# A transformer block on eight cores: transfer window, own tokens by exclusive or, small transfers rearranged

**Profiler page.** One profiled execution on the slowest core, in us unless ns is written; L12 is line 12 of the kernel. 1 busy time (PEld: TensorE's weight loads), 2 busy tenths in 40 slices (PEclk: granted clock), 3 DMA queues, 4 the chain that ended last, 5 costly groups with the idle time before them and its releaser, 6 DMA issues.

```text
span 782.2 us, 7953 instructions; the slowest of 8 cores (776.3 to 782.2 us)
## 1 busy us (share of the span) xinstructions
PE 678.5 (87%) x2808; PEld 527.3 (67%) x2808; DVE 637.8 (82%) x667; ACT 439.2 (56%) x615; POOL 34.2 (4%) x35
## 2 busy tenths in 40 slices
PE   4329998889699899878889968999999999997887
PEld 2318876666576687655767756887777777775666
DVE  1749979868989987866998798988788888887786
ACT  5524224246822353166767758876776767765545
POOL 1000000000000000010000000110101111000000
PEclk9758887778789999999999998999999999999799
DMA  8999999999999999999999999999999999999995
GB/s 251 342 324 321 334 344 339 340 336 336 345 341 341 333 340 333 348 334 342 339 340 339 339 333 337 341 338 338 333 345 340 340 332 342 339 343 328 300 320 196
DMA packets 36221, 258.63 MB, mean 331 GB/s; under 512 B 4043, under 2 KB 4299, under 8 KB 4949
## 3 DMA queue, kind: packets, MB, share of 16 engines
q1 hardware_dynamic: 35892, 256.55, 97.1%
q10 hardware_dynamic: 290, 1.58, 0.6%
HBM read 257.59 MB, written 0.52 MB: 330 GB/s over the span
## 4 chain that ended last, share of the span: by engine, by line
DMA 83%; DVE 8%; ACT 3%; PE 3%; SPq 1%; issue 1%; ACTq 0%
DMA raw<-in_stream 81%; DVE raw L858 5%; DVE w_lo L843 2%; DMA span<-in_span 2%; ACT w_hi L491 1%; ACT xhat L512 1%; PE bank L1205 1%; PE bank L1206 1%; PE bank L1198 1%; ACT h_hi L516 0%; SPq L404 0%; DVE k_nat L949 0%; ACT sq L533 0%; SPq L428 0%; ACT L732 0%
## 5 line engine op out<-in xcount | busy, mean ns | idle before, releaser
L843 DVE TENSOR_TENSOR w_lo<-raw,w_hi 128x1024 fp32r<-128x1024 f32 x290 | 348.6, 1244 | 80.7 <-ACT w_hi L491 77.5
L491 ACT ACTIVATE w_hi<-raw 128x1024 fp32r<-128x1024 f32 x290 | 293.8, 1053 | 166.5 <-DMA raw<-in_stream 141.7
L1175 PE MATMUL bank<-w_hi,h_hi 128*128 128x512 f32 x608 | 259.1, 426 | 73.6 <-DVE w_lo L843 63.2
L1177 PE MATMUL bank<-w_lo,h_hi 128*128 128x512 f32 x608 | 250.9, 413 | 0.0
L1176 PE MATMUL bank<-w_hi,h_lo 128*128 128x512 f32 x608 | 250.9, 413 | 0.0
L858 DVE SCALAR_TENSOR_TENSOR raw<-raw,c_row 128x2048 f32<-128x2048 f32 x88 | 199.6, 2286 | 14.2 <-DMA raw<-in_stream 13.7
L1175 PEld LDWEIGHTS bank<-w_hi,h_hi 128*128 128x128 f32 x608 | 122.9, 202 | 118.3 <-DVE w_lo L843 70.6
L1177 PEld LDWEIGHTS bank<-w_lo,h_hi 128*128 128x128 f32 x608 | 123.0, 202 | 27.3
L1176 PEld LDWEIGHTS bank<-w_hi,h_lo 128*128 128x128 f32 x608 | 123.2, 203 | 23.6
L1175 PE MATMUL bank<-w_hi,ff_hi 128*128 128x512 f32 x100 | 42.5, 425 | 8.1 <-DVE w_lo L843 7.9
L512 ACT ACTIVATE xhat<-xhat,mod,a 128x512 f32<-128x512 f32 x16 | 12.2, 808 | 65.9 <-DVE a L877 65.9
(11 more groups left out here) (162 smaller groups left out, 527.8 us busy)
## 6 DMA issues: line engine op xcount, KB each, us to landing
raw<-in_stream SPq DMA_DIRECT2D x239, 1024.0 KB, 12.4
x_tok<-in_x SPq DMA_DIRECT2D x4, 1024.0 KB, 11.7
x<-in_x_own ACTq DMA_DIRECT2D x1, 1024.0 KB, 16.1
raw<-in_stream SPq DMA_DIRECT2D x2, 512.0 KB, 7.5
ws<-in_w_s_t ACTq DMA_DIRECT2D x1, 512.0 KB, 10.4
out<-y SPq DMA_DIRECT2D x2, 256.0 KB, 4.9
vecs<-in_vecs SPq DMA_DIRECT2D x1, 65.0 KB, 20.1
wf_raw<-in_w_f SPq DMA_DIRECT2D x1, 64.0 KB
```

Source lines behind the costliest of these rows:

```text
L491: act.activation(w_hi[:, half % HALVES, :, :], raw[:, SLOT[s][hf], part:part + 2, :], ACT.Copy).then_inc(w_rounded, 1)
L843: dve.tensor_tensor(w_lo[:, SLOT[s][hf], part:part + 2, :], raw[:, SLOT[s][hf], part:part + 2, :], w_hi[:, half % HALVES, :, :].bitcast(F3 ...
L1175: pe.matmul(dst, lhsT=hi, rhs=wh, start=start, stop=False)
L1177: return pe.matmul(dst, lhsT=hi, rhs=wl, start=False, stop=stop)
```

**Timings so far.**

- time, median of 3 runs: 780.83 us
- the profiled execution: its time, and the span of its slowest core: 784.13 us, 782.2 us
- spans of the eight cores: 776.3 to 782.2 us
- busy: TensorE, VectorE, ScalarE: 87%, 82%, 56%
- bytes moved by the core's DMA engines: 258.63 MB, mean 331 GB/s
- queue of the stream, share of the 16 DMA engines' span: 97.1%
- chain that ended last: DMA, VectorE, ScalarE, TensorE: 83%, 8%, 3%, 3%
- SyncE's issue of c's row, its first one: 0.81 to 1.16 us
- own tokens (x_own): one issue of 1024.0 KB on ScalarE's queue

**Reference program.**

```python
mod = silu(c) @ w_ada + b_ada
shift1, scale1, gate1, shift2, scale2, gate2 = split(mod, 6)
h = rms_norm(x, g_mix) * (1 + scale1) + shift1
q, k, v, f_logit, u, vg = split(h @ w_in)          # 8 heads of 128, gMLP width 1024
attn = forgetting_attention(rms_norm(q), rms_norm(k), v, f_logit)
sgu = gelu(u) * (tril(w_s) @ layer_norm(gelu(vg)) + b_s)
x = x + gate1 * (concat(attn, sgu) @ w_out)
h2 = rms_norm(x, g_ffn) * (1 + scale2) + shift2
x = x + gate2 * (square(relu(h2 @ w_ff1)) @ w_ff2)
```

**Patch.** Six edits. The window is four for every unit. Of the own tokens only the first half is loaded into x1; the other half is made on VectorE: all rows of the fourth token block (which are the core's own tokens in their original column order) have their two column halves combined by exclusive or, before they are normed, and that is later combined with the loaded half, which leaves the other one, bit for bit. The rounding of the forget gate's weights on ScalarE moves from ahead of the first weight unit to behind unit KV 3, and the VectorE work on it from scale1 unit 4 to scale1 unit 14. c's row is issued by ScalarE, not by SyncE. The last 512 columns of y are added in two parts of 256, and the second part is stored by ScalarE.

```diff
 def window(p):
-    return 4 if p < len(PLAN) - 12 else 3
+    return 4
...
+        _, x_mixed = over(("under_mixed", [P, D - HALF], F32), ("x_mixed", [P, HALF], I32))
...
         def _(sp):
-            sp.dma_start(c_one[:, :], c_in).then_inc(c_loaded, 16)
             for b in range(NB):
...
+                first, end = Y_PARTS[n][0]
                 sp.wait_ge(y_ready, n + 1)
-                sp.dma_start(out[:, N * n:N * (n + 1)], y[:, n, :]).then_inc(y_stored, 16)
-            sp.wait_ge(y_stored, 32)
+                sp.dma_start(out[:, N * n + first:N * n + end], y[:, n, first:end]).then_inc(y_stored, 16)
+            sp.wait_ge(y_stored, 48)
...
+            act.dma_start(c_one[:, :], c_in).then_inc(c_loaded, 16)
             act.wait_ge(consts_made, CONSTS)
...
-            act.wait_ge(small_loaded, 64)
-            act.activation(wf[:, :, 0:H], wf_raw[:, :, :], ACT.Copy).then_inc(wf_rounded, 1)
-
             for s, unit in enumerate(PLAN):
...
+                if (name, u) == ("KV", 3):
+                    act.wait_ge(small_loaded, 64)
+                    act.activation(wf[:, :, 0:H], wf_raw[:, :, :], ACT.Copy).then_inc(wf_rounded, 1)
...
-                    act.dma_start(x1[:, :], x_own).then_inc(x_own_loaded, 16)
+                    act.dma_start(x1[:, 0:HALF], x_own[:, 0:HALF]).then_inc(x_own_loaded, 16)
...
+            first, end = Y_PARTS[1][1]
+            act.wait_ge(y_ready, 3)
+            act.dma_start(out[:, N + first:N + end], y[:, 1, first:end]).then_inc(y_stored, 16)
...
+            def mix_halves():
+
+                dve.wait_ge(x_loaded[NB - 1], 16)
+                dve.wait_ge(c_spread, 4)
+                dve.tensor_tensor(x_mixed[:, :], x_tok[:, NB - 1, 0:HALF].bitcast(I32), x_tok[:, NB - 1, HALF:D].bitcast(I32),
+                                  ALU.bitwise_xor).then_inc(x_halves_mixed, 1)
+
+            def other_half():
+
+                dve.wait_ge(x_own_loaded, 16)
+                dve.wait_ge(x_halves_mixed, 1)
+                dve.tensor_tensor(x1[:, HALF:D].bitcast(I32), x_mixed[:, :], x1[:, 0:HALF].bitcast(I32),
+                                  ALU.bitwise_xor).then_inc(x_other_made, 1)
...
-                dve.tensor_tensor(y[:, n, :], y[:, n, :], x1[:, at], ALU.add).then_inc(y_ready, 1)
+                for first, end in Y_PARTS[n]:
+                    dve.tensor_tensor(y[:, n, first:end], y[:, n, first:end], x1[:, N * n + first:N * n + end],
+                                      ALU.add).then_inc(y_ready, 1)
...
             for b in range(NB):
+                if b == NB - 1:
+                    mix_halves()
                 x_norm(b)
...
-                    if (m, t) == ("scale1", KU):
+                    if (m, t) == ("scale1", KC - 2):
...
+                if at == ("VG1", 3, 0):
+                    other_half()
```

More of the change, by code:

```diff
@@ L19 @@
 F32R = mybir.dt.float32r
+I32 = mybir.dt.int32
 BF16 = mybir.dt.bfloat16
@@ L161, in halves_done @@
     return 2 * (W_OF[name, u] + 1)
+Y_PARTS = (((0, N),), ((0, N // 2), (N // 2, N)))
 FINE = tuple(range(2 * FFK // KU - 7, 2 * FFK // KU))
 def window(p):
-    return 4 if p < len(PLAN) - 12 else 3
+    return 4
 def occupant(p, hf):
@@ L349, in block_program @@
         x_own_loaded = sem("x_own_loaded")
+        x_halves_mixed = sem("x_halves_mixed")
+        x_other_made = sem("x_other_made")
         gate_added = sem("gate_added")
@@ L1015, in x1_of @@
                 dve.wait_ge(x_own_loaded, 16)
+                dve.wait_ge(x_other_made, 1)
                 dve.tensor_tensor(x1_hat[:, at], bank[n][:, :], gate1_row[:, at], ALU.mult).then_inc(mix_scaled, 1)
```

**After the run.** The edit hardly moved the run time (-0.31%).

The changed kernel takes 778.43 us (median of 6 runs, 777.41 to 779.11), the kernel before 780.55 us in runs beside it (779.86 to 782.18): a ratio of 0.9969 with a 95% interval of 0.9954 to 0.9984. The forecast was 777.0 us, in a range of 774.8 to 779.8. The profiled execution took 778.52 us, with spans of 772.0 to 776.6 us over the cores. The profiled execution of the kernel before, at 784.13 us, lay 3.6 us above that kernel's own median. The two traces therefore differ by more than the two kernels do, and what follows leans on several cores and on further runs.

The account below looks back on a forecast made before the run. The prediction took the weight stream as the bound and summed 1.5 + 1.0 + 2.0 + 0.1 = 4.6 us of gain, cut to 3.8 for gaps reopening elsewhere. It forecast 777.0 us, between 774.8 and 779.8 in 8 of 10 cases.

Parts of the forecast that it names:

- The stream of weights is the bound, and a closed gap shortens the run nearly one for one.: Weight stream, DMA engines always busy at 339 GB/s from 500 to 600 us: fewer bytes or closed gaps shorten the run.
- The start, 1.0 us for the moved rounding and the earlier first issue: At the start: moving ScalarE's gate rounding gains up to 1 us, SyncE starts tokens 0.4 us earlier; 1.0 us counted together.
- Half of the own tokens not loaded, 1.5 us at the stream's rate: Own tokens' load: 0.52 MB less at 339 GB/s saves 1.5 us; exclusive ors fall where the stream sets the pace.
- The end, 3.2 us of closed gaps less 1.2 us for later landings: Stream from 725 us on: window of four gains 2.1 and 1.1 us, less 1.2 us for later, closer landings; leaves 2.0.
- the term taken back: At the end: 1.2 us deducted because with four under way units land later and the last ones closer together.
- The last columns in two parts, 0.1 us: Final store of y: its first part starts 0.3 us earlier, the second ends as before; 0.1 us gained.
- The allowance of 0.8 us for gains that come back elsewhere: Whole kernel: closed gaps partly reopen elsewhere, ring and engines being nearly full, so 3.8 us taken from the 4.6 summed.
- The rival, TensorE behind units that land bunched, 782 us: At the end: bunched final units, TensorE at low clock, 4 to 5 us more behind the stream; 782 us, no own chance.

**Why the prediction was right in the whole and wrong in its parts.**

The main cause of the measured gain is the rounding of the forget gate's weights, which no longer stands ahead of the first weight unit on ScalarE. Alone it took the kernel from 781.85 to 780.01 us (ratio 0.9959, 0.9937 to 0.9982). With it put back to its old place in the changed kernel, the ratio to the kernel before was 0.9991 (0.9979 to 1.0003), where the whole change had 0.9969. What the other five edits bring together lies between 0.3 us (mean span of the cores) and 1.3 us (medians), and the runs do not fix it better.

*The stream of weights is the bound, and a closed gap shortens the run nearly one for one.* That held up to the last 30 us and not in them. The last seven weight units are rounded in four chunks each, and the last sum ends about 23.5 us after the rounding of the first of them begins, in all kernels tried (means over the cores of 23.1 to 23.8 us), since TensorE is busy for 21.0 to 21.6 us of that. So what counts is when that unit has landed, and not when the stream ends.

*The start, 1.0 us for the moved rounding and the earlier first issue.* Right mechanism, mis-sized term. In order of the chain: ScalarE waited 17.98 us for small transfers and could go on only at 47.90 us. VectorE waited 12.97 us for the normed tokens' high part, which ScalarE makes right behind, and so did not sum the modulation units that had landed. Their buffers were not free, and SyncE waited 28.8 us in 10 waits for them at 30 to 110 us. With the rounding moved that was 13.8 us in 5 (slowest cores). The forecast took its price from the stretch of 40 to 60 us alone, where the mean over the cores was 326 GB/s. It was 321 GB/s at 60 to 80 us, and both stretches rose to 340 to 344. That is 0.74 MB, or 2.2 us at 339 GB/s, and the run with this edit alone gained 1.8 us by the medians, 1.7 us by the mean span of the cores and 3.2 us (1.4 to 4.9) by its ratio.

*Half of the own tokens not loaded, 1.5 us at the stream's rate.* This term failed in size. With this edit alone the ratio was 0.9990 (0.9966 to 1.0013), 0.75 us by the medians, within the noise. The stream gained 0.14 MB around that transfer, 0.4 us, and not 0.52 MB. The DMA engines were as busy as before and moved less, 333 to 336 GB/s for about 339 over 90 us: packets of half the size took more than half the time (205 ns for 376), and the stream's own packets took about 3 ns longer, of 385. Why they did was not tried, nor was the transfer of half the tokens without the two exclusive ors.

*The end, 3.2 us of closed gaps less 1.2 us for later landings.* This step failed. The gaps closed: the mean rate at 700 to 750 us rose from 325 to 339 GB/s, 0.7 MB or 2.1 us of stream. The forecast put part of the lost rate down to three under way moving less than four. It was the step down that cost it: with three throughout, 735 to 755 us ran at 342 GB/s, with the step from four to three at 327 to 330. But the term taken back was too small. With four under way the first chunked unit had landed only after 253.4 to 253.6 MB, with three after 252.6 to 252.7: 0.9 MB, or 2.6 us at 339 GB/s, where 1.2 us was reckoned. The two cancel. With the window alone changed the ratio was 0.9992 (0.9969 to 1.0014), and the changed kernel with three again for its last 12 units had 0.9967 against 0.9969.

*The last columns in two parts, 0.1 us.* The two half sums took 0.76 us where one whole took 0.69, and from the end of the last sum to the end of the span it was 2.3 us instead of 2.5. That agrees with 0.1 us. It was not run by itself, nor was the issue of c's row by ScalarE. In the kernels with the latter about 12.3 MB were moved by 40 us, against 12.0 to 12.2 in those without, which is about 0.5 us of stream.

*The allowance of 0.8 us for gains that come back elsewhere* pointed the right way and was too small; 4.6 us were summed and 2.1 us measured. That the time fell inside the forecast range is in good part luck: terms failed on either side, about 1.2 us too little at the start and about 3 us too much for the tokens and the end together, and they left a forecast 1.4 us too fast.

*The rival, TensorE behind units that land bunched, 782 us:* the part about the late landings was right, and it used up one term and no more. The clock was not what did it. The granted clock at 755 to 765 us was 0.83 in three cores of the kernel before and 1.00 in the others, and 0.98 to 1.00 in the changed kernel, yet the stretch to the last sum stayed as long (means of 23.6 and 23.5 us).

**What to carry to other kernels.**

In a kernel bound by one stream, look first for an engine that waits in program order for something small and early; what stands behind it frees buffers, and its price is the lost rate in all stretches where buffers come back late, not only in the first. For the end, count not when the stream is over but how many bytes must have moved before the unit that starts the last unbroken run of work has landed: here one more transfer under way closed a gap in the rate and put that unit later, and the two cancelled. When one profiled execution lies some microseconds above the kernel's median, take rates and gaps from all its cores before pricing them.

**What the runs showed of the hardware.**

Three transfers of 1 MB under way move as much as four once the stream is even, 339 GB/s with either, while a step down from four to three leaves a dip of some 10 us (shares of 0.80 to 0.96 over the cores of the kernel before) and 327 GB/s in the 20 us behind it, where three throughout moved 342 (means over the cores). In the kernel before and the changed one all eight cores held 337 to 342 GB/s at 600 to 700 us. The Trainium skill, HBM Reference, section Specifications (TRN2), says that two cores of a pair that stream together get about 358 GB/s each; the trace lies 5% below that, at a DMA share of 1.00.

Fewer bytes on a second queue did not give the stream their full price: of 0.52 MB it gained 0.14. The second queue's share of the engines at 335 to 370 us fell from 13.2% to 9.7% while its bytes fell by a third, and its packets of 4096 bytes took 186 to 217 ns over the cores, where those of 8192 had taken 352 to 422. The Trainium skill, DMA: Bandwidth & Descriptors, section Queues, rings and completion order, says that each DMA engine goes round its queues packet by packet. The traces agree so far that both queues moved at once; they do not show the order of turns.

VectorE's exclusive or of 128 x 1024 int32 took 1.22 us. What two of them cost the run was not measured apart from the halved load that they serve.
